# Bias table in 32-row blocks, a smaller scratch and mask, and a new order of the front loads in a windowed-attention layer on eight cores

## Chip, cores and metric

The kernel runs on the 8 NeuronCores of one Trainium2 chip. Each core computes 2,048 of the 16,384 tokens with 128 tokens of halo on either side; the cores don't talk to each other. The metric is the device time of the slowest core, in microseconds.

## The reference

One encoder layer over x (16384 x 1024, fp32), with all channels in two groups:

```python
h = rmsnorm(x, pre_norm_g)
q, k, v, g_a, u_p, g_p = split(h @ w_in)          # 512, 128, 128, 512, 512, 512 columns
a = banded_attention(q, k, v, rel_bias, sink) * silu(g_a)   # 8 query heads, 2 kv heads, |i - j| <= 128
p = multiscale_pool(u_p, pool_w, pool_scale) * silu(g_p)    # centred means over 2, 4, 8, 16 tokens
x = x + rmsnorm(concat(a, p) @ w_out, post_norm_g)
```

In the attention each block of 128 queries sees 384 keys. To a score comes a bias that depends on key position minus query position alone (32 buckets per head), and pairs further apart than 128 are masked with -1e30. A learned sink logit per head joins the softmax's sum.

## The kernel before

**Stages.** A core has 18 token tiles e of 128 tokens (16 and the two of the halo). For each: the load of x, `xq.e` (ScalarE: sum of squares), `xr.e` (GpSimd: 1 / root), `xs.e` (VectorE, for e < 10: scaled to bf16), `xt.e` (TensorE: eight transposes, VectorE: copy to `hT`). From `hT` TensorE projects, in segments of 512 tokens: `k.i`, `v.i`, `q.s.c`, `u.s.c`, `ga.s.c`, `gp.s.c`. The first q segment is done in four jobs `qj.0` to `qj.3`, each with a quarter of the contraction, so that it can follow the weights as they land. `qk.b.c` are the scores of query block b for two heads (c and 4 + c): TensorE multiplies, VectorE adds the bias `B` and takes the row maximum in one pass (L820), ScalarE takes the exponent (L748). `pt`/`dt` turn the result (TensorE or DMA), `pv` multiplies by v, `on`/`ot` normalise and turn, `oh.t.half` is the output product, whose squares ScalarE sums (L756); `sr.t`, `of.t`, `rs.t` (GpSimd, VectorE, GpSimd) are the second norm and the residual, `st.t` the store. `warm.n.i` are n filler matmuls of 128 columns.

**Order.** One list, ORDER_TEXT, is the order of the work of all engines: each engine walks it and issues, for every token, what is its own. Engines are in order, so what stands ahead in the list on the same engine is done ahead. TensorE's results go through a ring of five PSUM banks, assigned from the list.

**Loads.** SyncE issues nearly all transfers, all on one queue, and walks the same list. W_in comes in 18 jobs of 512 KB (kv: 0 and 1, q: 2 to 5, u: 6 to 9, ga: 10 to 13, gp: 14 to 17); `cast.j` scales a job to bf16 on GpSimd and ScalarE. Jobs 0 to 9 go to areas that are not needed yet (`os`, `Wout_b`, `G`), the other loads to six slots (`slots`). Ahead of the list SyncE issues x tiles 0 to 3, jobs 0 and 1, x tile 4, jobs 2 to 5, x tile 5; later ones wait for their slot. ScalarE issues the small ones: gains, relative bias, onehot table, sink rows, mask rows.

**Bias table.** TensorE multiplies the 32-bucket table (tiled to 128 rows: 16 copies of 8 heads) with a onehot table in fp32 (L506), ScalarE copies the middle of the result (L690) between columns of -1e30 set by GpSimd, and the 128 rows of 512 are written to a scratch in DRAM (L693). Once it is there, eight loads, one per head, make the Toeplitz table `B`: partition p reads 384 values from column p on, 8 partitions from each of the 16 copies. SyncE waits for the scratch at token `xs.2` and loads heads 0, 4, 1, 5 there, and heads 2, 6, 3, 7 at `xs.3`, followed by jobs 6 to 9 and `poolw`. VectorE waits for the first four at its first score and for the others at its third (`qk.0.2`). The token `bias` on GpSimd waits for sink and mask rows, makes the mask `mneg` (L934) and copies the sink values to the edge columns of `B`.

**End.** At `qk.15.3` ScalarE takes one square root (L751) that makes it load the table for it; token tile 15's norm is finished on ScalarE and VectorE.

Of the kernel before, what the change touches and what calls it, by code (L numbers as in the profile page):

```python
# [75 lines left out]
qk.1.1 pt.0.3 wa.0.0.0 cast.10 cast.11 cast.12 yt.0.0 u.0.1 pt.1.0 wa.0.1.0 wa.0.1.1 on.0 cast.13 pv.0.2  # L76
qk.1.2 yt.0.1 wa.0.2.0 wa.0.2.1 pv.0.3 wa.0.2.2 u.0.2 u.0.3 k.2
qk.1.3 ga.0.0
qk.2.0 cast.14 ga.0.1 cast.15 wout.0 gate.ga.0.0 cast.16 pt.1.1 cast.17 wout.1
qk.2.1 pt.1.2 yt.0.2 ga.0.2 wa.0.3.0 pt.1.3 ga.0.3 pt.2.0 gp.0.0 gate.ga.0.1 gate.ga.0.2 pv.1.0 pv.1.1  # L80
qk.2.2 post.0.0 gate.ga.0.3 gp.0.1 wa.0.3.1 wa.0.3.2 wa.0.3.3 gate.gp.0.0
qk.2.3 post.0.1 pp.0.0 gate.gp.0.1 yt.0.3 pp.0.1 uc.1 wout.2 pv.1.2 pv.1.3 v.2 wa.1.0.0 on.1 u.1.0 wout.3
# [157 lines left out]


# [50 lines left out]
def build_nc():  # L292
# [119 lines left out]
    def sp_program():  # L412
# [45 lines left out]
        for i in range(4):  # L458
            load(i)
        for i in range(2):  # L460
            load_w_in(i, early[i], f"lw{i}")
        load(4)
        for i in range(2, 6):
            load_w_in(i, early[i], f"lw{i}")
        load(5)
        for tok in ORDER:
# [8 lines left out]
            elif tok[0] == "ld":  # L475
                t = tok[1]
                sp.wait_ge(sig[f"os{t % 2}"], 16 * (t // 2 + 1))
                load(LOAD_NO["rs", t] + NSLOT)
            elif tok in LOAD_NO and tok[0] != "rs":
                i = LOAD_NO[tok]  # L480
                if i + NSLOT < len(LOADS):
# [3 lines left out]
                if tok == ("xs", 2):  # L485
                    sp.wait_ge(sig["scr"], 16)
                    for h in (0, 4, 1, 5):
                        load_bias(h)
                if tok == ("xs", 3):
                    for h in (2, 6, 3, 7):  # L490
                        load_bias(h)
                    for i in range(6, EARLY):
                        load_w_in(i, early[i], f"lw{i}")
                    sp.dma_start(out=poolw_f, in_=poolw_d.rearrange("g c d -> c g d")).then_inc(sig["ld_late"], 16)
# [596 lines left out]
```

## Time and profile before

| | |
|---|---|
| time, median of 3 runs (lowest to highest) | 274.54 us (273.95 to 274.9) |
| the profiled execution: its time | 274.84 us |
| its span, core 2, the slowest (cores: 269.1 to 273.7) | 273.7 us |
| busy: TensorE, VectorE, ScalarE, GpSimd | 249.6, 179.8, 180.1, 147.8 us |
| start of TensorE's first matmul | 10.4 us |
| chain that ended last, share of TensorE | 75% |

The profile is one execution; its times count from the first instruction of core 2. The time of the execution is 1.1 us more than the span.

### The profile page before, as it was taken

The page shows a single profiled execution, that of the slowest core. Times are in us where ns is not written, and L with a number is a line of the kernel's source. Part 1 is how long each engine was busy: PE and PEld are TensorE (multiplying, and loading weights), DVE is VectorE, ACT ScalarE, POOL GpSimd, SP SyncE. Part 2 cuts the span into 40 slices and gives each one's busy share as a digit, 9 for nine tenths or more (in the row PEclk, how much of TensorE's full clock was granted, in tenths as well). Part 3 has the DMA queues.
Part 4 walks back from the last instruction along what each step waited for, and adds up shares of the span by engine and source line. Part 5 has one row for each costly group of instructions (what it writes and reads, how often), then busy time and mean ns, then how long its engine had stood idle before and what let it go on. Part 6 is the DMA issues. An engine that isn't in the chain of part 4 may idle for free.

```text
span 273.7 us, 7552 instructions; the slowest of 8 cores (269.1 to 273.7 us)
## 1 busy us (share of the span) xinstructions
PE 249.6 (91%) x2042; PEld 146.6 (54%) x2042; DVE 179.8 (66%) x454; ACT 180.1 (66%) x462; POOL 147.8 (54%) x200
## 2 busy tenths in 40 slices
PE   0487989999999999999989999999999999998971
PEld 0275574655565545556566766765455565455540
DVE  5252246676696677676576656787675587896655
ACT  2655657996965595774596777576695586775722
POOL 2355325478865787583088691516097176215483
PEclk9999999999999999999999999999999999999997
DMA  5999999966598839749853969999864467799425
GB/s 149 287 331 305 266 247 348 319 212 192 136 319 276 186 82 250 151 97 184 231 72 79 138 215 187 209 148 201 220 153 70 108 164 79 209 186 229 149 117 190
DMA packets 55271, 52.63 MB, mean 192 GB/s; under 512 B 40448, under 2 KB 43168, under 8 KB 55232
## 3 DMA queue, kind: packets, MB, share of 16 engines
q1 hardware_dynamic: 54272, 51.65, 76.2%
q10 hardware_dynamic: 960, 0.51, 0.6%
q8 instruction: 18, 0.29, 0.5%
q14 instruction: 21, 0.17, 0.4%
HBM read 34.06 MB, written 8.65 MB: 156 GB/s over the span
## 4 chain that ended last, share of the span: by engine, by line
PE 75%; DMA 9%; issue 5%; DVE 4%; ACT 2%; POOL 2%; ACTq 0%; SPq 0%; DVEq 0%; POOLq 0%
PE ring L575 32%; PE ring L662 15%; PE sS L604 6%; PE ob L627 4%; DMA sb_PT<-sb_P 3%; DMA sb_upT<-onehot 3%; PE ring L542 3%; PE ring L551 3%; PE ring L563 3%; DMA y<-sb_slots 2%; PE ring L531 2%; PE ring L614 2%; PE ob L579 1%; PE ring L635 1%; PE ring L645 1%
## 5 line engine op out<-in xcount | busy, mean ns | idle before, releaser
L575 PE MATMUL ring<-sb_hT,sb_Win_b 128*128 128x512 bf16 (+4 forms) x608 | 111.6, 334 | 0.9 <-DVE sb_hT L786 0.8
L748 ACT ACTIVATE sb_P<-sb_sc,sb_nm 128x385 bf16<-128x385 f32 x128 | 78.0, 611 | 44.0 <-DVE sb_nm L820 26.4
L820 DVE CUSTOM_DVE_ANT_0 sb_sc<-sS,sb_B 128x385 f32<-128x385 f32 x128 | 66.6, 555 | 28.2 <-PE sS L604 14.8
L575 PEld LDWEIGHTS ring<-sb_hT,sb_Win_b 128*128 128x128 bf16 x608 | 53.6, 98 | 46.8 <-issue 2.5
L662 PE MATMUL ring<-sb_Wout_b,sb_G 128*128 128x512 bf16 x256 | 60.0, 379 | 0.1
L662 PEld LDWEIGHTS ring<-sb_Wout_b,sb_G 128*128 128x128 bf16 x256 | 24.2, 98 | 26.5 <-issue 1.0
L1020 POOL TENSOR_TENSOR sb_slots<-sb_os,sb_slots 128x1024 f32<-128x1024 f32 x14 | 33.3, 2392 | 2.7 <-DVE sb_os L883 2.7
L918 POOL TENSOR_SCALAR sb_r<-sb_ms 128x1 f32<-128x1 f32 x15 | 4.5, 302 | 50.7 <-ACT sb_junk L756 50.4
L604 PE MATMUL sS<-sb_kz,sb_qT 128*128 128x384 bf16 x128 | 31.8, 327 | 0.0
L756 ACT ACTIVATE sb_junk<-ring 128x512 bf16<-128x512 f32 x32 | 18.8, 589 | 11.4 <-PE ring L662 10.8
L683 ACT ACTIVATE sb_junk<-sb_slots 128x1024 bf16<-128x1024 f32 x18 | 19.0, 1055 | 9.4 <-DMA sb_slots<-x_ext 9.1
L883 DVE SCALAR_TENSOR_TENSOR sb_os<-ring,sb_rstd,sb_gpost 128x512 f32<-128x512 f32 x30 | 21.1, 745 | 6.1 <-POOL sb_rstd L920 6.1
L748 ACT ACTIVATION_READ_ACCUMULATOR sb_P<-sb_sc,sb_nm 128x1 f32 x128 | 24.1, 188 | 0.0
L982 POOL TENSOR_TENSOR sb_ta<-sb_upT 128x527 f32<-128x527 f32 x16 | 17.5, 1096 | 11.7 <-ACT sb_upT L735 10.3
L727 ACT ACTIVATE sb_tt<-ring 128x512 f32<-128x512 f32 x32 | 18.8, 586 | 6.5 <-PE ring L575 3.5
L796 DVE SCALAR_TENSOR_TENSOR sb_G<-sb_tt,ring 128x512 bf16<-128x512 f32 x32 | 21.3, 681 | 1.9 <-ACT sb_tt L727 1.9
L912 POOL TENSOR_SCALAR sb_r<-sb_ms 128x1 f32<-128x1 f32 x18 | 4.5, 250 | 33.1 <-ACT sb_junk L683 32.7
L779 DVE TENSOR_SCALAR sb_xb<-sb_slots,sb_rstd 128x1024 bf16<-128x1024 f32 x10 | 7.8, 784 | 17.5 <-POOL sb_rstd L914 11.9
L627 PEld LDWEIGHTS ob<-sb_v,sb_PT 128*128 128x128 bf16 x384 | 16.3, 98 | 5.4 <-issue 0.5
L627 PE MATMUL ob<-sb_v,sb_PT 128*128 128x64 bf16 x384 | 18.2, 193 | 0.3 <-DVE sb_onorm L849 0.3
L849 DVE TENSOR_TENSOR sb_onorm<-ob,sb_rden 128x512 bf16<-128x512 f32 x16 | 11.1, 692 | 10.9 <-PE sS L604 3.2
L786 DVE COPY sb_hT<-ring 128x1024 bf16<-128x1024 bf16 x18 | 12.2, 687 | 7.6 <-PE ring L531 7.6
(94 smaller groups left out, 331.2 us busy)
## 6 DMA issues: line engine op xcount, KB each, us to landing
sb_slots<-x_ext SPq DMA_DIRECT2D x34, 512.0 KB, 5.7
y<-sb_slots SPq DMA_DIRECT2D x14, 512.0 KB, 4.1
sb_slots<-w_in SPq DMA_DIRECT2D x8, 512.0 KB, 12.5
sb_slots<-w_out SPq DMA_DIRECT2D x8, 512.0 KB, 5.4
sb_Wout_b<-w_in SPq DMA_DIRECT2D x4, 512.0 KB, 13.4
sb_G<-w_in SPq DMA_DIRECT2D x4, 512.0 KB, 13.2
sb_B<-tab_scr SPq DMA_DIRECT2D x8, 192.0 KB, 12.8
sb_os<-w_in SPq DMA_DIRECT2D x2, 512.0 KB, 12.1
```

Of the source, the lines that this page charges most:

```text
L575: m = pe.matmul(bank(tok)[:, off:off + m_], lhsT=Win_b[:, dk, wcol:wcol + 128], rhs=hT[:, dk, col:col + m_], start=(dk == 0), stop=(dk == 7))
L604: m = pe.matmul(sS[:, g, 1 - g:385 - g], lhsT=qT[s % 2][:, c, (b % 4) * 128:(b % 4 + 1) * 128], rhs=kz[:, g, b * 128:b * 128 + 384], start ...
L627: m = pe.matmul(ob[:, h * 64:(h + 1) * 64], lhsT=PT[:, (n - 1) % NPT, 3 * g + j, :], rhs=v[:, (b + j) % RING_V, 64 * g:64 * g + 64], start ...
L662: m = pe.matmul(bank(tok), lhsT=lhs, rhs=Wout_b[:, ek, half * 512:(half + 1) * 512], start=(ek == 4), stop=(ek == 3))
L683: act.activation(out=junk[:], in_=slot(("xs", e)), func=AF.Square, scale=1.0 / 32.0, accum_out=ms[:, e:e + 1]).then_inc(sig["act_sq"], 1)
L727: act.activation(out=tt[:, (n - 1) % 2, :], in_=bank(tok), func=AF.Tanh, scale=0.5).then_inc(sig["act_tanh"], 1)
L748: act.activation(out=P[:, (n - 1) % 3, 31 + 385 * g:416 + 385 * g], in_=sc[:, g, :], func=AF.Exp, bias=nm[:, g:g + 1], scale=-1.0, accum_o ...
L756: act.activation(out=junk[:, 0:512], in_=bank(tok), func=AF.Square, scale=1.0 / 32.0, accum_out=ms2[:, t, half:half + 1]).then_inc(sig["ac ...
L796: dve.scalar_tensor_tensor(out=G[s % 2][:, c + (4 if which == "gp" else 0), :], in0=tt[:, (n - 1) % 2, :], scalar=1.0, in1=bank(tok[1:]), ...
L820: dve.tensor_tensor_reduce(out=sc[:, g, :], in0=sS[:, g, 0:385], in1=B[:, 4 * g + c, ::-1], scale=-1.0, scalar=3e38, op0=ALU.add, op1=ALU. ...
L883: dve.scalar_tensor_tensor(out=os_[:, t % 2, cols], in0=bank(("oh", t, half)), scalar=rstd2[:, t:t + 1], in1=gpost[:, cols], op0=ALU.mult, ...
L1020: pool.tensor_tensor(out=slot(tok), in0=os_[:, t % 2, :], in1=slot(tok), op=ALU.add).then_inc(sig["pool_res"], 1)
```

## The change

1. The relative bias is tiled to 32 rows and not 128 (4 copies of 8 heads, heads in the order 0, 1, 4, 5, 2, 3, 6, 7). The fp32 product has 32 rows, the scratch 4 copies.
2. `B` is loaded in eight blocks of 32 partitions x 4 heads x 288 columns: block i takes rows 32 (i mod 4) on and the four heads of k = i // 4, all from copy i mod 4. The columns that aren't loaded are masked; VectorE sets all of `B` to -1e30 at its start. `B` has 386 columns and another order of heads, and the score pass reads it with that.
3. The mask rows are one row of 1 KB; GpSimd sets the area to 1.0 first, and ScalarE waits for that.
4. The front loads have a list of their own, FRONT_TEXT, in which bias blocks, x tiles 6 to 9, jobs 6 to 9 and `poolw` are mixed.
5. ORDER_TEXT is new ahead of `qk.3.2` and from `qk.12.0` on; between them it is the same. The token `bias` stands behind `xr.0`, `xq.4` ahead of the casts, `xt.4` ahead of `k.0`, `xq.7` to `xq.9` around `q.0.3` ahead of `k.1`.
6. The single square root is taken behind the square of `oh.14.0` and not at `qk.15.3`.

```diff
-xq.0 xs.0 xq.1 warm.8.0 xs.1 xs.2 xt.0 xq.2 xq.3 xt.1 xr.0 xr.1 xr.2 xr.3 cast.0 xs.3 xt.2 xt.3 xq.4 warm.8.1 warm.8.2 cast.1 xr.4 cast.2 warm.8.3
-    xs.4 k.0 v.0 xt.4 qj.0 bias qj.1 xs.5 qj.2 cast.3 cast.4 cast.5 xq.5 xq.6 qj.3 xs.6 xr.5 xr.6 xr.7 xr.8 q.0.0 q.0.1 q.0.2 xt.5 warm.8.4 xq.7 xt.6 xs.7
-    k.1 xq.8 xq.9 warm.8.5 warm.12.6 xs.8 v.1 warm.12.7 xt.7 xt.8
-qk.0.0 xr.9 q.0.3 q.1.0
-qk.0.1 q.1.1 xs.9 pt.0.0
-qk.0.2 q.1.2 cast.6 pt.0.1 cast.7 xt.9 pv.0.0 pt.0.2 cast.8 cast.9
-qk.0.3 q.1.3 pv.0.1
-qk.1.0 uh edge u.0.0
+warm.8.0 xs.0 xs.1 xs.2 xq.0 xr.0 bias xr.1 xr.2 xr.3 xr.4 xt.0 xs.3 xt.1 xq.1 xt.2 xq.2 xq.3 xt.3 warm.8.1 xq.4 warm.8.2 warm.8.3 cast.0 cast.1
+    cast.2 warm.8.4 xs.4 xt.4 cast.3 k.0 cast.4 cast.5 v.0 qj.0 qj.1 xr.5 xs.5 xr.6 xs.6 qj.2 qj.3 xq.5 xq.6 q.0.0 xr.7 warm.8.5 q.0.1 q.0.2 xt.5 xt.6
+    xq.7 xq.8 q.0.3 warm.12.6 xq.9 k.1 warm.12.7 xs.7 xs.8 v.1 xt.7 xt.8
+qk.0.0 q.1.0 xr.8 q.1.1
+qk.0.1 xr.9 pt.0.0 cast.6
+qk.0.2 q.1.2 xs.9 cast.7 cast.8 cast.9
+qk.0.3 pv.0.0 q.1.3 pt.0.1 pt.0.2
+qk.1.0 u.0.0 uh pv.0.1 edge cast.10 cast.11 wa.0.0.0 xt.9 pv.0.2 pt.0.3 u.0.1 yt.0.0
...
-qk.15.1 ot.13 oh.12.1 of.11 dt.14.3 pv.14.0 pt.15.0 sr.13 pv.14.1 pv.14.2 pv.14.3
-qk.15.2 oh.13.0 rs.12 on.14 rs.13 pt.15.1
-qk.15.3 st.10 sr.14 ot.14 ld.9 st.11 of.12 of.13 pv.15.0 oh.13.1 st.12 oi.14.0 oi.14.1 st.13 st.14 oh.14.0 pt.15.2 pt.15.3 oh.14.1 on.15 pv.15.1
-    pv.15.2 pv.15.3 oi.15.0 ot.15 of.14 of.15 rs.14 rs.15 oi.15.1 sr.15 oh.15.0 oh.15.1 st.15
+qk.15.1 rs.11 ot.13 of.11 sr.13 oh.12.1 pv.14.0 dt.14.3
+qk.15.2 st.10 pv.14.1 pt.15.0 pt.15.1 of.12 oh.13.0 pv.14.2 pv.14.3 ld.9 on.14 oh.13.1
+qk.15.3 st.11 st.12 oi.14.0 st.13 ot.14 rs.12 rs.13 of.13 pv.15.0 pv.15.1 oi.14.1 pt.15.2 oh.14.0 sr.14 st.14 st.15 pt.15.3 on.15 oh.14.1 rs.14
+    pv.15.2 pv.15.3 oi.15.0 ot.15 oi.15.1 oh.15.0 oh.15.1 of.14 of.15 sr.15 rs.15
...
+FRONT_TEXT = """
+slot.0 slot.1 slot.2 slot.3 slot.4 early.0 early.1 early.2 early.3 early.4 early.5 slot.5 slot.6 slot.7 bias.0 slot.8 bias.1 bias.2 slot.9 bias.3
+    bias.4 bias.5 bias.6 early.6 early.7 bias.7 early.8 early.9 poolw.0
+"""
...
-        def load_bias(h):
-
-            sp.dma_start(out=B[:, h, h // 4:h // 4 + 384], in_=bass.AP(tab_scr.tensor, h * 512, [[TAB_COPY + 8, 16], [1, 8], [1, 384]])).then_inc(sig[f"hank{h % 4 // 2}"], 16)
+        def load_bias(i):
+
+            k, rows = i // 4, i % 4 * 32
+            c0 = 96 - rows
+            sp.dma_start(out=B[rows:rows + 32, 4 * k:4 * k + 4, 1 + c0:1 + c0 + 288],
+                         in_=bass.AP(tab_scr.tensor, (i % 4) * TAB_COPY + k * 2048 + 96, [[1, 32], [512, 4], [1, 288]])).then_inc(sig[f"hank{k}"], 16)
...
+            elif kind == "bias":
+                sp.wait_ge(sig["scr"], 16)
+                sp.wait_ge(sig["dve_b"], 1)
+                load_bias(i)
...
-        pe.matmul(ring[:, 0, :], lhsT=relb, rhs=ohs, start=True, stop=True).then_inc(sig["pe_group"], 1)
+        pe.matmul(ring[0:32, 0, :], lhsT=relb, rhs=ohs, start=True, stop=True).then_inc(sig["pe_group"], 1)
...
-        act.dma_start(out=mrow1, in_=kmask_ends_d[:, :, :]).then_inc(sig["ld_sink"], 16)
+        act.wait_ge(sig["pool_mrow"], 1)
+        act.dma_start(out=mrow1[0:1], in_=kmask_ends_d[:, :, :]).then_inc(sig["ld_sink"], 16)
...
-                if tok == ("qk", 15, 3):
-                    act.activation(out=std15[:], in_=rstd[:, 0:1], func=AF.Sqrt).then_inc(sig["act_root"], 1)
...
+                if tok == ("oh", 14, 0):
+                    act.activation(out=std15[:], in_=rstd[:, 0:1], func=AF.Sqrt).then_inc(sig["act_root"], 1)
...
+        dve.memset(B[:], NEG).then_inc(sig["dve_b"], 1)
...
-                    dve.tensor_tensor_reduce(out=sc[:, g, :], in0=sS[:, g, 0:385], in1=B[:, 4 * g + c, ::-1], scale=-1.0, scalar=3e38,
+                    dve.tensor_tensor_reduce(out=sc[:, g, :], in0=sS[:, g, 0:385], in1=B[:, 4 * (c // 2) + 2 * g + c % 2, 1 - g:386 - g][:, ::-1], scale=-1.0, scalar=3e38,
...
+        pool.memset(mrow1, 1.0).then_inc(sig["pool_mrow"], 1)
```

## Rows read from the trace of the kernel before

**Rows 1.** Table of stretches: busy us (instructions) by engine, clock, DMA share, GB/s.
```profile
10.40:42.00 31.60, 27.34 (x247) 19.49 (x248) 12.46 (x18) 18.16 (x34) 13.18 (x28) 1.00 1.00 290
32.00:42.00 10.00, 8.16 (x108) 6.64 (x107) 5.31 (x8) 6.02 (x12) 2.87 (x7) 1.00 1.05 247
42.00:240.00 198.00, 196.78 (x1588) 113.42 (x1587) 139.39 (x376) 141.52 (x373) 115.89 (x143) 1.00 0.76 180
240.00:268.00 28.00, 25.49 (x210) 13.68 (x208) 20.33 (x52) 15.79 (x49) 14.18 (x15) 1.00 0.70 172
```

**Rows 2.** Chain of waits, front: start us, us, what.
```profile
10.39 2.04 PE ring L506 x2
...
18.13 2.56 PE ob L579 x24
20.69 1.99 PE ring L542 x8
22.67 1.79 PE ring L551 x32
...
26.32 7.07 PE ring L563 x32
...
33.83 0.45 PE ob L579 x8
...
36.79 1.16 ACT sb_junk L683 x2
...
41.88 1.89 PE ring L575 x8
```

**Rows 3.** TensorE's waits, 10.5 to 42: us, times, longest.
```profile
PE ring L563 <- DVE sb_hT L786: 1.4, 1, 1.4
```

**Rows 4.** Load issues: duration ns, first and last start us; KB, us to landing.
```profile
12.58 4.98 SPq L427 DMA_DIRECT2D sb_slots<-x_ext  x4
...
sb_slots<-x_ext SPq DMA_DIRECT2D x1, 512.0 KB, 15.9
...
sb_slots<-x_ext SPq DMA_DIRECT2D x2, 512.0 KB, 17.6
...
L439 SPq DMA_DIRECT2D sb_B<-tab_scr x8: 631/684/1473, 21.8 to 28.5; - x8
...
sb_B<-tab_scr SPq DMA_DIRECT2D x1, 192.0 KB, 10.8
...
sb_B<-tab_scr SPq DMA_DIRECT2D x1, 192.0 KB, 13.9
...
L418 SPq DMA_DIRECT2D sb_G<-w_in x4: 1037/1706/2161, 30.0 to 34.7; - x4
...
sb_G<-w_in SPq DMA_DIRECT2D x1, 512.0 KB, 12.9
...
sb_sinkb<-attn_sink_rows ACTq DMA_DIRECT2D x1, 4.0 KB, 9.2
```

**Rows 5.** Timeline of the front: start us, us, engine, line.
```profile
4.12 1.98 DVE L769 MEMSET sb_kz<- 64x2304 bf16 x1 [0.54 <-issue]
...
9.87 0.22 POOL L912 TENSOR_SCALAR sb_r<-sb_ms 128x1 f32<-128x1 f32 x1 [1.20 <-ACT sb_junk L683]
10.24 0.57 POOL L914 TENSOR_TENSOR sb_rstd<-sb_r,sb_nhalf 128x1 f32<-128x1 f32 x1
...
21.10 0.72 POOL L934 TENSOR_SCALAR sb_mneg<-sb_tb 128x256 bf16<-128x256 f32 x1
```

**Rows 6.** Timeline of the tail.
```profile
257.47 1.28 ACT L751 ACT_TABLE_LOAD   x1
...
261.72 0.49 PE L614 MATMUL ring<-sb_ident,sb_P 128*128 128x128 bf16 x6 [1.25 <-DVE sb_os L883]
...
263.23 0.60 ACT L756 ACTIVATE sb_junk<-ring 128x512 bf16<-128x512 f32 x1 [2.25 <-PE ring L662]
...
265.45 0.30 POOL L918 TENSOR_SCALAR sb_r<-sb_ms 128x1 f32<-128x1 f32 x1
```

More of the change, by code:

```diff
@@ L74 @@
-qk.0.3 q.1.3 pv.0.1
-qk.1.0 uh edge u.0.0
[L76 to L82, printed above, removed]
@@ new lines @@
+qk.0.0 q.1.0 xr.8 q.1.1
[3 more added lines that the diff above has]
+qk.1.0 u.0.0 uh pv.0.1 edge cast.10 cast.11 wa.0.0.0 xt.9 pv.0.2 pt.0.3 u.0.1 yt.0.0
+qk.1.1 cast.12 pv.0.3 u.0.2
+qk.1.2 wa.0.1.0 wa.0.1.1 cast.13 yt.0.1 k.2 pt.1.0
+qk.1.3 pt.1.1 wa.0.2.0 cast.14 wa.0.2.1 wa.0.2.2 cast.15 u.0.3 cast.16 cast.17 pt.1.2
+qk.2.0 ga.0.0 ga.0.1 on.0 yt.0.2 wout.0
+qk.2.1 wa.0.3.0 ga.0.2 ga.0.3 gate.ga.0.0 gate.ga.0.1 pt.1.3 pt.2.0 pt.2.1 wa.0.3.1 wa.0.3.2 pv.1.0 pv.1.1
@@ L85 @@
+qk.2.2 gp.0.0 post.0.0 gp.0.1 pv.1.2 gate.ga.0.2 gate.ga.0.3 gate.gp.0.0 gate.gp.0.1 wa.0.3.3
+qk.2.3 u.1.0 post.0.1 yt.0.3 pv.1.3 uc.1 pp.0.0 gp.0.2 pp.0.1 wout.1 v.2 on.1
+qk.3.0 wout.2 wout.3 wout.4 post.0.2 dt.3.0 dt.3.1 pv.2.0 pt.2.2 pt.2.3 pv.2.1
+qk.3.1 wa.1.0.0 wa.1.1.0 wa.1.1.1 yt.1.0 u.1.1 gp.0.3 gate.gp.0.2 gate.gp.0.3 ot.0 pv.2.2 on.2 u.1.2 pv.2.3
 qk.3.2 ga.1.0 pp.0.2 ga.1.1 yt.1.1 xq.10 post.0.3 wout.5 wa.1.2.0 ot.1 pv.3.0 pv.3.1 wa.1.2.1 wa.1.2.2 gate.ga.1.0
@@ L239 @@
 LOAD_NO = {t: i for i, t in enumerate(LOADS)}
+FRONT_TEXT = """
+slot.0 slot.1 slot.2 slot.3 slot.4 early.0 early.1 early.2 early.3 early.4 early.5 slot.5 slot.6 slot.7 bias.0 slot.8 bias.1 bias.2 slot.9 bias.3
+    bias.4 bias.5 bias.6 early.6 early.7 bias.7 early.8 early.9 poolw.0
+"""
+FRONT = [token(word) for word in FRONT_TEXT.split()]
+N_FRONT = sum(kind == "slot" for kind, i in FRONT)
 def slot_freed(tok):
@@ L456, in store @@
             sp.dma_start(out=y_d[t * 128:(t + 1) * 128, 512:1024], in_=src[:, 512:1024]).then_inc(sig[f"oh{t % 2}"], 16)
[L458 to L465, printed above, removed]
+        for kind, i in FRONT:
+            if kind == "slot":
+                if i >= NSLOT:
+                    for name, n in slot_freed(LOADS[i - NSLOT]):
+                        sp.wait_ge(sig[name], n)
+                load(i)
+            elif kind == "early":
+                load_w_in(i, early[i], f"lw{i}")
+            elif kind == "bias":
+                sp.wait_ge(sig["scr"], 16)
+                sp.wait_ge(sig["dve_b"], 1)
+                load_bias(i)
+            elif kind == "poolw":
+                sp.dma_start(out=poolw_f, in_=poolw_d.rearrange("g c d -> c g d")).then_inc(sig["ld_late"], 16)
         for tok in ORDER:
@@ L484, in sp_program @@
                     load(i + NSLOT)
[L485 to L494, printed above, removed]
                 if tok == ("cast", NJOB - 1):
@@ L689, in act_program @@
                     act.wait_ge(sig["pe_group"], 1)
-                    act.copy(out=tab[:, 127:384], in_=ring[:, 0, 127:384]).then_inc(sig["act_tab"], 1)
+                    act.copy(out=tab[:, 127:384], in_=ring[0:32, 0, 127:384]).then_inc(sig["act_tab"], 1)
                     act.wait_ge(sig["pool_tab"], 2)
                     act.wait_ge(sig["act_tab"], 1)
-                    act.dma_start(out=bass.AP(tab_scr.tensor, 0, [[TAB_COPY, 16], [512, 8], [1, 512]]), in_=tab).then_inc(sig["scr"], 16)
+                    act.dma_start(out=bass.AP(tab_scr.tensor, 0, [[TAB_COPY, 4], [512, 8], [1, 512]]), in_=tab).then_inc(sig["scr"], 16)
             elif kind == "cast" and "act" in CAST_BY[tok[1]]:
@@ L933, in pool_program @@
                 pool.wait_ge(sig["ld_sink"], 32)
+                pool.wait_ge(sig["pool_mrow"], 1)
                 pool.tensor_scalar(out=mneg[:], in0=mrow1, scalar1=-1.0, scalar2=-NEG, op0=ALU.add, op1=ALU.mult).then_inc(sig["pool_mneg"], 1)
-                pool.tensor_copy(out=B[:, 0:4, 384:385], in_=sinkb[:, 0:4].unsqueeze(2)).then_inc(sig["pool_bias"], 1)
-                pool.tensor_copy(out=B[:, 4:8, 0:1], in_=sinkb[:, 4:8].unsqueeze(2)).then_inc(sig["pool_bias"], 1)
+                pool.wait_ge(sig["dve_b"], 1)
+                pool.tensor_copy(out=B[:].rearrange("p (k g c) w -> p k g c w", k=2, g=2)[:, :, 0, :, 385], in_=sinkb[:, 0:4].rearrange("p (k c) -> p k c", k=2)).then_inc(sig["pool_bias"], 1)
+                pool.tensor_copy(out=B[:].rearrange("p (k g c) w -> p k g c w", k=2, g=2)[:, :, 1, :, 0], in_=sinkb[:, 4:8].rearrange("p (k c) -> p k c", k=2)).then_inc(sig["pool_bias"], 1)
             elif kind == "edge":
@@ L1063 @@
         "w_in": np.ascontiguousarray(np.asarray(w_in, np.float32).reshape(D, D_IN)),
-        "rel_bias_x16": np.ascontiguousarray(np.tile(np.asarray(rel_bias, np.float32), (1, 16))),
+        "rel_bias_x4": np.ascontiguousarray(np.tile(np.asarray(rel_bias, np.float32)[:, [0, 1, 4, 5, 2, 3, 6, 7]], (1, 4))),
         "onehot": _onehot_table(),
@@ L1077 @@
         km = mask_full[lo:lo + EXT]
-        ends = np.ones((128, 2, 128), np.float32)
+        ends = np.ones((1, 2, 128), np.float32)
         ends[0, 0] = km[:128]
```

44 lines of the change are left out of this document (21 added, 23 removed).

## Prediction

> **What bounds the kernel now.** I read the busy shares of the page first: TensorE is busy for 249.6 of the 273.7 us. The table of stretches [rows 1] says where the other 24 us lie: 10.4 before its first matmul, 4.3 between 10.4 and 42 (27.34 busy of 31.60), 1.2 in the 198 us up to 240, 2.5 from there to 268, and the 5.7 behind its last matmul. In the same rows the DMA share is 1.00 up to 42: the front is one full transfer stream beside a short list of work. The time can fall only by what TensorE's queue gains ahead of 42 us, and by what the tail gains; what lies between is a full queue, shifted as a whole. The chain of waits [rows 2] gives the steps of the front in order, TensorE's waits [rows 3] its longest gap there, and the load issues [rows 4] the stream: time of issue plus time to landing.
>
> **The stream now.** By [rows 4], `xs.5` lands at 12.6 + 15.9 = 28.5. `xs.8` is the last issue of the same group, which ends at 17.56, so it starts near 16.4 and lands near 34.0: three x tiles in 5.5 us, 1.83 each. The first head's bias lands at 21.8 + 10.8 = 32.6, the last at 28.5 + 13.9 = 42.4. Seven heads and two x tiles lie between: (9.8 - 3.66) / 7 = 0.88 us a head, an estimate. W_in job 9 lands at 34.7 + 12.9 = 47.6, so jobs 6 to 9 take 1.3 each.
>
> **Bytes taken out.** The mask rows shrink from 128 KB to 1, the relative bias from 16 to 4, the scratch write from 256 to 64: 331 KB, at an x tile's rate (512 KB in 1.83 us) 1.2 us, all ahead of `xs.5`. A bias load has 128 rows to fetch as before, of 1,152 bytes and not 1,536. The trace has no transfer out of one copy into 32 partitions. By its bytes one costs 0.88 x 0.75 = 0.66 us, by its count of rows 0.88. I take 0.8, nearer to the count, since [rows 1] show that the stretch of the bias loads runs below the rate of the whole front (247 against 290 GB/s), and keep both ends for the range.
>
> By these prices: `xs.5` 28.5 - 1.2 = 27.3; `xs.8`, now behind load 0, 34.0 - 1.2 + 0.8 = 33.6; loads 1 and 2 at 35.2, `xs.9` 37.0, load 3 37.8, loads 4 to 6 at 40.2, jobs 6 and 7 at 42.8, load 7 at 43.6, jobs 8 and 9 at 46.2 (now 47.6). SyncE stands in front of load 0 until the scratch is written, at 21.8 now [rows 4]; the stream then holds some ten us of earlier tiles, so the halt opens no hole, and the issues queued behind it (`xs.8`, the loads, jobs 6 to 9, `poolw`) land in the stream's own order.
>
> **A rule against the blocks.** The rows just named have the bias loads slow. The Trainium skill ("SBUF — State Buffer", The DMA port swizzle) says that 32 neighbouring partitions reach 8 of the 16 ports, with a limit near 218 GB/s. By it a block of 147 KB takes 0.68 us, an estimate from the page; at the stretch's 247 GB/s it takes 0.60. The sum stays either way; what the rule would add is a reason why a block may take longer than its bytes, which rival B prices from rows.
>
> **Added work ahead of the first tiles.** VectorE clears `B` (3,088 columns) behind the two clears of `kz`, 1.98 us for 2,304 columns [rows 5]: at that rate 2.65 us, 6.1 to 8.8, and its first `xs` moves by some 0.2. Nothing waits for that: TensorE is in the fp32 product until 12.43 [rows 2].
> GpSimd gets the `bias` step ahead of `xr.1`. It waits for the sink rows, issued at 2.5 and landed 9.2 later, 11.7 [rows 4]; then comes the mask, 0.72 [rows 5], and two small copies, 1.2 with the gaps. Behind it are queued `xr.1` to `xr.4`. `xr.1`, at 9.87 now, starts near 12.9, and each takes 0.95 (9.87 to 10.81, [rows 5]), so `xr.3` ends at 15.9. VectorE's `xs.3` (0.75, behind another pass of 0.7) then ends at 17.2 and `xt.3` on TensorE at 18.35; now it ends at 18.13, where the fillers start [rows 2]. 0.2 us lost, because the fp32 product keeps TensorE away anyway. Were that cover gone, the step would cost the full 3.
>
> **The order of the front on TensorE.** Now, behind `xt.3`: 24 fillers 2.56, `k.0` 1.99, `v.0` 1.79, `xt.4` and the gap of 1.4 [rows 3] up to 26.32, `qj` 7.07, end 33.39 [rows 2]; that leaves 0.46 for `xt.4`. In the new order x tile 4 is loaded and squared before the casts, eight fillers more (0.45 at the rate of 33.83, [rows 2]; 0.86 at the rate of the 24) and `xt.4` stand ahead of `k.0`, and the gap goes: 2.56 + 0.45 + 0.46 + 1.99 + 1.79 + 7.07 = 14.3, from 18.35 to 32.7, 0.7 earlier. The weights don't bind: the fourth `qj` job starts at 30.9, four us behind the landing of its tile, which stands ahead of `xs.5` in the stream (27.3).
> Behind `qj`: fillers 0.45, `xt.5` and `xt.6` 0.9, fillers 0.65, `k.1` 1.05 (from 34.9, when `hT` 6 is there), fillers 0.65, `v.1` 1.0, `xt.7` and `xt.8` 0.9, so 38.5; then VectorE's copy 0.7 and the steps between, and `q.1.0` starts at 39.6. Now it starts at 41.88, since `xq.8` stands behind the copies of `k.1` on ScalarE, and the chain `xq.8`, `xr.8`, `xs.8`, `xt.8`, `hT` runs openly from 36.79 [rows 2]. In the new order `xq.8` stands ahead of `q.0.3` and `k.1`, and with its tile there at 33.6 it starts near 34.9, behind `q.0.2` and `xq.7`. The same steps, 5.1 us, are then over at 40.0 at the latest, and 0.4 of them are waits for TensorE's own queue. **Front: 2.3 us**, 0.7 from the gap ahead of `qj` and 1.6 from the open chain.
> Two tests stand behind it. VectorE needs loads 0 to 3 at 39.5, landed 37.8, and loads 4 to 7 at `qk.0.2`, which comes two projections, one pair of scores and one turn after `q.1.0`: 39.6 + 3.5 + 0.4 + 0.3 + 0.4 = 44.2, landed 43.6. The slack is 0.6 us where it was about 4. `u.0.0` comes near 49, and job 9 lands at 46.2.
>
> **The tail.** Behind the exponents of `qk.15.3` ScalarE loads the square-root table at 257.47 for 1.28 us, takes one root, 0.20, and only then squares `oh.13.1` [rows 6]. From there go `sr.13` on GpSimd, `of.13` on VectorE, and TensorE, which idles 1.25 us until VectorE has got so far, at 261.72 [rows 6]. The change puts load and root behind the square of `oh.14.0`, where ScalarE idles 2.25 us [rows 6], enough for 1.48. The gain is TensorE's 1.25; the 5.7 us behind the last matmul stay. The many moves of the last four blocks change no count of instructions; their bounds are nothing and the 2.5 us of idle time in [rows 1]. **Tail: 1.2 us.**
> ScalarE goes on 1.28 us after the start of the load. The Trainium skill ("ScalarE: Activation LUTs", What ACT_TABLE_LOAD costs) gives the same 1.28 and a drain of 1.38 beside it, of which the trace has no sign. By the page the move would be worth up to 2.7 and the time 269.6; by the row 1.5 at most.
>
> **Sum.** 2.3 + 1.2 = 3.5 us off the profiled execution's 274.84 gives 271.3; that execution is 0.3 above the median of 274.54, so against the median it is 271.0.
>
> **Rivals.** A measurement of this kernel can tell about 0.3% (0.8 us) from no change.
> *A, half of it.* Only one of the two places pays. For: `sr.14` is queued behind two long adds on GpSimd until 265.45 [rows 6], so the tail may keep its length however early the square is; and the front's later tiles are still fed by a full stream. Against: TensorE's waits of both places are in the trace. Front alone 272.2, tail alone 273.3.
> *B, the blocks are slow: slower than before.* All 32 rows of a block read one stretch of one copy, where a head's load read 16 copies, and land in a quarter of the partitions. If a block costs twice a head's 0.88, 1.8 us, load 7 lands at 43.6 + 8 x 1.0 = 51.6, 7.4 after its use; VectorE's queue stands at `qk.0.2`, and TensorE's next scores behind it: 278.4. It decides from (0.6 + 3.5) / 8 = 0.5 us over my price, 1.3 us a block. Against: a head's load is slow for its bytes already, and the count of rows is the same.
> *C, more than forecast.* All 4.3 us of idle time between 10.4 and 42 and the 2.5 of the tail go: 267.7. Against: the gaps around `xt.1` to `xt.3` grow by the late `xr.1`.
> *D, nothing.* The gaps come back at `qk.0.2`, by a load 7 some 2 us late (1.1 us a block), and the tail keeps its length: 273.7 to 275.4.
>
> **Chances.** The forecast (270.0 to 272.0) 0.42, A 0.20, C 0.12, D 0.14, B 0.12. Faster than 273.7: forecast, A, C and a little of D's neighbourhood, 0.75; within 0.3% 0.13; slower 0.12. The range goes from 268.2 (most of C) to 274.6 (most of D) and leaves out B and the ends of C and D.
>
> **What would show it.** `xr.1` near 12.9 and `xt.3` ending near 18.3; no wait of TensorE between `v.0` and the `qj` jobs, which start near 25.6; `q.1.0` near 39.6; the last `B` load landed near 43.6 with no wait of VectorE at its fifth score pass; blocks at 0.66 to 0.9 us; no table load between the last exponent and the next square; under 0.5 us of idle time on TensorE near 260. It is wrong if `qk.0.2` waits for `B`, if a block takes over 1.3 us, if TensorE idles more than now in 12 to 20 us, or if the table load holds the square of `oh.14.1`.

## The result, and the profile after

The changed kernel takes 270.65 us (median of 4 runs, 269.97 to 271.66), the kernel before on the same chip 274.72 (273.95 to 275.16): ratio 0.985, 95% interval 0.9815 to 0.9889, some 4 us less (3.0 to 5.1 by the interval). The forecast was 271.0. The profiled execution took 271.18, its span is 269.9 on core 5, the slowest.

The table of stretches of core 5 (columns as in [rows 1], which are of core 2):

```profile
10.40:42.00 31.60, 28.17 (x253) 19.77 (x252) 12.86 (x21) 19.56 (x38) 14.62 (x29) 1.00 1.02 282
32.00:42.00 10.00, 9.07 (x107) 6.81 (x106) 5.82 (x11) 7.43 (x16) 2.85 (x7) 1.00 1.06 234
42.00:240.00 198.00, 195.50 (x1592) 113.00 (x1591) 138.72 (x373) 140.00 (x371) 114.95 (x142) 1.00 0.76 177
240.00:268.00 28.00, 24.19 (x206) 13.22 (x202) 23.06 (x56) 16.33 (x49) 16.08 (x16) 1.00 0.68 199
```

TensorE idles 3.4 us between 10.4 and 42, where it was 4.3. In the last row TensorE's work ends ahead of 268: the last matmul ends at 264.46, and up to there some 0.3 us are idle in place of 2.5. Between the two there is no gain: core 5 idles 2.5 us where core 2 did 1.2 before, and on the mean of the cores the way from the first `q.1.0` to the first score pass of `qk.12.0` takes 168.2 us in both kernels. The bytes are fewer and the stream runs no faster (234 against 247 GB/s from 32 to 42 us).

The chain of waits of the front, to be read against [rows 2]:

```profile
3.38 9.24 DMA sb_tb<-kmask_ends
...
16.77 0.56 DVE sb_hT L794
...
17.45 0.76 DVE sb_xb L787
...
18.35 1.01 PE ring L537 x8
19.36 3.35 PE ob L585 x32
22.71 0.45 PE ring L537 x8
23.16 1.73 PE ring L548 x8
24.89 1.79 PE ring L557 x32
26.67 5.62 PE ring L569 x26
...
33.83 1.17 ACT sb_junk L690 x2
...
39.70 0.70 DVE sb_hT L794
...
40.65 3.61 PE ring L581 x16
```

The chain begins with the landing of a mask row of 1 KB, 9.24 us after its issue; up to then the step `bias` holds GpSimd. `qj` starts at 26.67 by this chain (26.51 by the timeline), no earlier than before (26.32, core 2). `q.1.0` starts at 40.65, before at 41.88. TensorE's waits of 10.5 to 42 have lost the one on line 563 of [rows 3]; of the 2.9 us on line 537, 2.5 lie ahead of 18.4, between the x tiles 0 to 3:

```profile
PE ring L537 <- DVE sb_xb L787: 2.9, 4, 1.8
PE ring L581 <- DVE sb_hT L794: 0.5, 1, 0.5
```

The eight block loads (duration in ns, first and last start in us), and their time from issue to landing; of before in [rows 4]:

```profile
L448 SPq DMA_DIRECT2D sb_B<-tab_scr x8: 330/430/1848, 23.4 to 31.3; - x8
...
DMA to landing us min/median/max: 7.8/10.0/13.7
```

The last block lands at 31.3 + 13.7 = 45.0, before its use at 46.2. The timeline of core 5, front and tail, for [rows 5, 6]:

```profile
6.69 2.63 DVE L777 MEMSET sb_B<- 128x3088 f32 x1 [0.59 <-issue]
...
12.84 0.40 POOL L944 TENSOR_SCALAR sb_mneg<-sb_tb 128x256 bf16<-128x256 f32 x1 [3.78 <-DMA sb_tb<-kmask_ends]
...
13.70 0.22 POOL L921 TENSOR_SCALAR sb_r<-sb_ms 128x1 f32<-128x1 f32 x1
```

```profile
255.04 0.60 ACT L761 ACTIVATE sb_junk<-ring 128x512 bf16<-128x512 f32 x1 [1.39 <-PE ring L668]
...
258.99 1.03 PE L668 MATMUL ring<-sb_Wout_b,sb_G 128*128 128x512 bf16 x4
...
259.68 1.28 ACT L765 ACT_TABLE_LOAD   x1
260.97 0.20 ACT L765 ACTIVATE sb_std<-sb_rstd 128x1 f32<-128x1 f32 x1
261.08 0.58 ACT L761 ACTIVATE sb_junk<-ring 128x512 bf16<-128x512 f32 x1
261.49 0.38 PE L641 MATMUL ring<-sb_ident,sb_onorm 128*128 128x128 bf16 x4 [0.20 <-DVE sb_onorm L857]
...
261.92 0.30 POOL L927 TENSOR_SCALAR sb_r<-sb_ms 128x1 f32<-128x1 f32 x1 [0.39 <-ACT sb_junk L761]
263.75 0.60 ACT L761 ACTIVATE sb_junk<-ring 128x512 bf16<-128x512 f32 x1 [2.00 <-PE ring L668]
```

The first row is the square of `oh.13.1`; in the new list it stands ahead of the exponents of `qk.15.3`. These end at 257.28 with no table load behind them. Where the load now stands, TensorE waits for nothing of it, but the square of `oh.14.1` does: its products (second row) end at 260.02, and it starts behind load and root at 261.08, with no idle time of ScalarE ahead of it on any of the eight cores. `sr.14` waits for that square and starts at 261.92, with GpSimd idle for 0.39 ahead of it; before, it stood queued until 265.45.

### The profile page after: what moved, and what is told of

The parts are those of the page before. It is cut to its first block, busy times and chain, and to the rows that moved or that the text cites. A ratio compares the mean times of both kernels' runs of the same rounds, so it can differ in the third digit from the quotient of the medians.

```text
span 269.9 us, 7572 instructions; the slowest of 8 cores (266.5 to 269.9 us)
## 1 busy us (share of the span) xinstructions
PE 248.3 (92%) x2042; PEld 146.3 (54%) x2042; DVE 183.0 (68%) x455; ACT 180.5 (67%) x462; POOL 148.0 (55%) x201
## 4 chain that ended last, share of the span: by engine, by line
PE 83%; DMA 6%; issue 3%; DVE 2%; ACT 1%; POOL 1%; ACTq 1%; DVEq 0%; POOLq 0%; SPq 0%
PE ring L581 35%; PE ring L668 20%; PE sS L610 7%; PE ob L633 4%; DMA sb_tb<-kmask_ends 4%; DMA sb_PT<-sb_P 3%; PE ring L557 3%; PE ring L548 3%; PE ring L537 2%; PE ring L569 2%; PE ring L620 2%; PE ring L641 1%; PE ob L585 1%; PE ring L651 1%; POOL sb_rstd L923 1%
## 5 line engine op out<-in xcount | busy, mean ns | idle before, releaser
L755 ACT ACTIVATE sb_P<-sb_sc,sb_nm 128x385 bf16<-128x385 f32 x128 | 78.2, 612 | 38.9 <-DVE sb_nm L828 29.9
L1031 POOL TENSOR_TENSOR sb_slots<-sb_os,sb_slots 128x1024 f32<-128x1024 f32 x14 | 33.3, 2392 | 0.0
L927 POOL TENSOR_SCALAR sb_r<-sb_ms 128x1 f32<-128x1 f32 x15 | 4.5, 300 | 49.4 <-ACT sb_junk L761 49.2
L921 POOL TENSOR_SCALAR sb_r<-sb_ms 128x1 f32<-128x1 f32 x18 | 5.2, 291 | 29.4 <-ACT sb_junk L690 28.9
L633 PE MATMUL ob<-sb_v,sb_PT 128*128 128x64 bf16 x384 | 19.0, 193 | 0.3
L537 PE MATMUL ring<-sb_ident,sb_xb 128*128 128x128 bf16 x144 | 12.3, 239 | 4.4 <-DVE sb_xb L787 3.5
```

What stands on the lines that cost most here:

```text
L633: m = pe.matmul(ob[:, h * 64:(h + 1) * 64], lhsT=PT[:, (n - 1) % NPT, 3 * g + j, :], rhs=v[:, (b + j) % RING_V, 64 * g:64 * g + 64], start ...
L755: act.activation(out=P[:, (n - 1) % 3, 31 + 385 * g:416 + 385 * g], in_=sc[:, g, :], func=AF.Exp, bias=nm[:, g:g + 1], scale=-1.0, accum_o ...
L1031: pool.tensor_tensor(out=slot(tok), in0=os_[:, t % 2, :], in1=slot(tok), op=ALU.add).then_inc(sig["pool_res"], 1)
```

## The experiments

Since cores differ by some 3 us among themselves, I read five places in the trace of every kernel on all eight cores and took the mean: the first matmul of `qj`, that of `q.1.0`, VectorE's first score pass of `qk.0.2` (which needs the last of the table), its first of `qk.12.0` (where the new tail order begins), and the end of TensorE's last matmul. "Tail" is the last less the one before. Ratios are to the kernel before, from runs on the same chip, with 95% intervals.

| kernel | ratio | `qj` | `q.1.0` | `qk.0.2` | `qk.12.0` | last | tail |
|---|---|---|---|---|---|---|---|
| before | 1 | 25.4 | 41.3 | 46.7 | 209.6 | 266.1 | 56.5 |
| changed | 0.9852 (0.9815 to 0.9889) | 25.6 | 39.9 | 45.4 | 208.1 | 262.6 | 54.5 |
| e1 old tail | 0.9960 (0.9938 to 0.9981) | 25.9 | 40.3 | 45.9 | 207.9 | 264.2 | 56.3 |
| e2 new tail alone | 0.9933 (0.9909 to 0.9956) | 25.7 | 41.6 | 46.6 | 209.4 | 264.2 | 54.8 |
| e3 root alone | 0.9978 (0.9954 to 1.0003) | 25.4 | 42.0 | 47.1 | 210.5 | 265.7 | 55.2 |
| e7 root back | 0.9883 (0.9856 to 0.9910) | 25.9 | 40.3 | 45.8 | 208.6 | 263.1 | 54.5 |
| e4 orders alone | 0.9950 (0.9920 to 0.9979) | 27.3 | 41.6 | 48.6 | 211.6 | 266.4 | 54.8 |
| e5 table alone | 0.9966 (0.9930 to 1.0001) | 25.9 | 41.7 | 46.8 | 210.1 | 266.4 | 56.3 |
| e6 `bias` later | 0.9841 (0.9802 to 0.9880) | 24.6 | 40.3 | 46.1 | 208.4 | 262.8 | 54.4 |
| e8 last block late | 1.0031 (1.0003 to 1.0059) | 25.9 | 40.2 | 49.6 | 213.5 | 267.9 | 54.4 |
| e9 tile 8 first | 0.9863 (0.9833 to 0.9892) | 25.5 | 39.8 | 45.7 | 208.0 | 262.4 | 54.4 |
| e10 fewer fillers | 0.9853 (0.9826 to 0.9880) | 25.4 | 40.0 | 45.8 | 208.7 | 263.1 | 54.4 |
| e11 `bias` later, tile 8 first | 0.9851 (0.9823 to 0.9878) | 23.7 | 38.9 | 45.4 | 207.8 | 262.2 | 54.4 |
| e12 all three | 0.9830 (0.9801 to 0.9858) | 23.7 | 38.8 | 45.3 | 207.9 | 262.3 | 54.4 |

Kernels with the same front differ by up to 0.4 us at `q.1.0`, and before, e2 and e3 by 0.7; smaller differences in these columns aren't read, but the tails of one order agree within 0.4. There is one trace of each kernel, and they come from more than one chip: the kernel before took 274.7 us beside the changed kernel, 275.5 beside e1, e2, e3 and e7, 276.4 beside e4, e5, e6 and e8, and 275.7 beside the last four. The other columns are not corrected for that and can be off by a microsecond against the ratios; a tail, a difference within one trace, is not.

**e1, e2, e3, e7: front against tail, order against root.** e1 is the changed kernel with the old list from `qk.12.0` on and the root at its old place; e2 the kernel before with the new list there and the root moved; e3 the kernel before with the root alone moved; e7 the changed kernel with the root alone put back.

```diff
-                if tok == ("qk", 15, 3):
-                    act.activation(out=std15[:], in_=rstd[:, 0:1], func=AF.Sqrt).then_inc(sig["act_root"], 1)
...
+                if tok == ("oh", 14, 0):
+                    act.activation(out=std15[:], in_=rstd[:, 0:1], func=AF.Sqrt).then_inc(sig["act_root"], 1)
```

This is e3; e7 is its reverse on the changed kernel; e1 and e2 add the lines of the list below:

```diff
-qk.12.1 wa.3.3.2 ot.10 oh.8.1 wa.3.3.3 dt.12.1 ga.3.2 ot.11
-qk.12.2 sr.9 gate.ga.3.1 v.4
...
+qk.12.2 sr.9 gate.ga.3.1 v.4 dt.12.2
```

> The changed kernel with the order of the last four blocks and the place of the square root as before; table, loads and front order stay changed. Read from the two traces: the first score pass starts 1.4 us earlier on the mean of eight cores, the last matmul 3.5 us earlier. If front and tail add up, this kernel gains the front's share alone, 1.4 to 1.9 us (ratio 0.993 to 0.995). By the recorded prediction it would be 2.3 us (0.992). Rival: the tail's gain is only possible behind the new front, then this kernel shows it too and stands at 0.986.

> The kernel before with the changed kernel's order from qk.12.0 on and its place of the square root. If the tail's gain stands alone: 1.9 to 2.1 us, ratio 0.992 to 0.993, and TensorE idle under 0.6 us from 240 to its last matmul. By the recorded prediction 1.2 us (0.9955).

> The kernel before with nothing changed but the place of the square root (behind the square of oh.14.0). Theory: the table load in front of the square of oh.13.1 is the whole of TensorE's 1.25 us wait, so 1.2 us, ratio 0.9955. Rival: the wait only moves (pt.15.3 or the squares behind the load), then 0 to 0.4 us, and the order of the blocks is what gains.

> The changed kernel with nothing undone but the place of the square root (back at qk.15.3). If the load is what held the tail: the gain shrinks by 1.2 us, ratio to before 0.990. Rival, the order of the blocks gains by itself and has other squares behind the load: within 0.3 us of the changed kernel, 0.986.

By the last matmul, e1 and e2 take 1.9 us each off the 266.1, and both together 3.5; by the ratios it is 1.1 and 1.8 us, and 4.1 together. Both intervals exclude 1, so each place pays without the other; whether they pay equally stays open. In e1 the stall is back, with the table load ahead of it. TensorE's waits of core 5 of e1 from 240 on, and then its timeline:

```profile
PE ring L620 <- DVE sb_os L891: 1.2, 1, 1.2
```

```profile
254.21 1.28 ACT L758 ACT_TABLE_LOAD   x1
255.51 0.20 ACT L758 ACTIVATE sb_std<-sb_rstd 128x1 f32<-128x1 f32 x1
255.62 0.58 ACT L763 ACTIVATE sb_junk<-ring 128x512 bf16<-128x512 f32 x1
...
258.46 0.49 PE L620 MATMUL ring<-sb_ident,sb_P 128*128 128x128 bf16 x6 [1.24 <-DVE sb_os L891]
```

e3 shortens the tail from 56.5 to 55.2, the 1.25 us of the forecast; its ratio, 0.9978, can't be told from 1, so this is read from the trace alone. But e7, with the root at the old place in the new order, has the same tail as the changed kernel, 54.5. Its ratio, 0.9883, lies between what I expected of the two explanations (0.990 and 0.986), and its front came 0.4 to 0.5 us later; the tail decides. On its core 5 the load (first row, the timeline) is followed by no wait of TensorE but for one of 0.3 (second row, TensorE's waits from 236):

```profile
253.76 1.28 ACT L758 ACT_TABLE_LOAD   x1
```

```profile
PE ring L641 <- DVE sb_onorm L857: 0.3, 1, 0.3
```

So the new order alone gives 2.0 and the move of the root nothing on top of it: either edit removes the same stall. The new list does it by its place for `oh.13.1`, ahead of `qk.15.3`: the square that the load held up before is over when the load comes. Of the 2.0, 1.4 is idle time of TensorE (2.2 to 0.8, mean of the cores). The other 0.6 is busy time, with the same number of TensorE's instructions in the stretch (419); no run shows what shortens it.

**e4, e5: table against order.** e4 is the kernel before with both new lists and the root moved, but the old table, scratch and mask rows, the loads being those of heads; e5 is the changed kernel with all lists and the root of before.

```diff
+        for kind, i in FRONT:
...
+            elif kind == "bias":
+                sp.wait_ge(sig["scr"], 16)
+                load_bias((0, 4, 1, 5, 2, 6, 3, 7)[i])
```

```diff
-qk.0.0 q.1.0 xr.8 q.1.1
...
+qk.0.0 xr.9 q.0.3 q.1.0
```

> All new orders (work and front loads) and the new place of the root, but the table of before: 16 copies, 256 KB of scratch, 128 KB of mask, one load of 192 KB per head in the places of the blocks, no clear of B. If the bytes pay for the front: it loses the 1.2 us that the 331 KB were priced at, ratio to before 0.989 to 0.990. Rival: orders alone gain and the bytes are hidden, 0.985 to 0.987.

> Table, scratch and mask of the change (blocks of 32 rows, clear of B), but the order of work, the order of the front loads and the place of the root as before. If the bytes count by themselves: x tile 8 lands 1.2 us earlier, but xq.8 stands behind the copies of k.1 on ScalarE, which are not earlier; gain 0 to 0.5 us (0.998 to 1.0). Rival: blocks cost more than heads, slower by up to 1 us (1.004).

Neither half is seen to pay by itself in the front: `q.1.0` comes at 41.6 and 41.7, against 41.3 before and 39.9 in the changed kernel. By its ratio e4 gains 1.4 us, less than its tail alone, and the interval of e5 reaches 1. The new order with the old table is worse further on: `qk.0.2` 1.9 us later than before, and `qk.12.0` 2.0, which its own tail of 54.8 just makes good by the last matmul (266.4 against 266.1). Its core 3 shows why (VectorE's and TensorE's waits up to 52):

```profile
DVE sb_sc L823 <- DMA sb_B<-tab_scr: 2.3, 1, 2.3
```

```profile
PE ring L534 <- DVE sb_xb L782: 4.7, 4, 3.5
PE sS L607 <- DVE sb_nm L823: 1.5, 2, 1.2
```

The table is waited for at the fifth score pass (on seven of the eight cores, 0.8 to 2.7 us), and the step `bias`, now early, waits for 128 KB of mask rows: it starts at 14.07 on this core. The small table is what lets the new order pay. It gives nothing in the old order, which is held by its own sequence: e5 has the wait of 1.4 us on `qj` still, and its tile 8 lands at 34.4 (mean) while `xq.8` starts at 36.6, behind the copies of `k.1`, with ScalarE never idle ahead of it.

**e8: the price of a late block.** The last block's load stands behind jobs 8, 9 and `poolw`.

```diff
-    bias.4 bias.5 bias.6 early.6 early.7 bias.7 early.8 early.9 poolw.0
+    bias.4 bias.5 bias.6 early.6 early.7 early.8 early.9 poolw.0 bias.7
```

> The changed kernel with bias load 7 as the last of the front loads, behind jobs 8 and 9 and poolw. It lands near 48.5 where the trace of the changed kernel has 45.05, and its first reader qk.0.2 scores at 46.2. Theory (a late block stops VectorE and with it TensorE one for one): 2.0 to 2.3 us slower than the changed kernel (0.993). Rival: TensorE has q.1.3 and u.0.0 to do meanwhile and hides it, under 0.5 us (0.986).

All eight cores wait, 3.0 to 4.9 us each at the longest. Core 6's waits between 38 and 60:

```profile
DVE sb_sc L828 <- DMA sb_B<-tab_scr: 4.3, 1, 4.3
PE sS L610 <- DVE sb_nm L828: 3.5, 2, 3.2
```

The load is issued at 35.3 and lands 13.7 later; the fifth score pass moves by 4.2 (mean) and the last matmul by 5.3, 4.9 by the ratios. That is more than twice the 2.0 to 2.3 that I expected, and more than the pass itself moved; where the last microsecond comes from stays open. So this landing is on the path, with a slack of about a microsecond in the changed kernel and no cover behind it.

**e6, e9, e11: what bounds the front now.** e6 puts `bias` behind `xr.4`; e9 issues x tile 8 ahead of SyncE's halt for the scratch; e11 does both.

```diff
-warm.8.0 xs.0 xs.1 xs.2 xq.0 xr.0 bias xr.1 xr.2 xr.3 xr.4 xt.0 xs.3
+warm.8.0 xs.0 xs.1 xs.2 xq.0 xr.0 xr.1 xr.2 xr.3 xr.4 bias xt.0 xs.3
```

```diff
-slot.5 slot.6 slot.7 bias.0 slot.8 bias.1
+slot.5 slot.6 slot.7 slot.8 bias.0 bias.1
```

> The changed kernel with the token bias behind xr.4 and not behind xr.0. In the changed kernel's trace the step waits on GpSimd for the mask row until 12.8, xr.1 starts at 13.7 and xt.3 ends at 19.36. Theory: this wait sets the start of the 32 fillers and with them all of the front, so without it xt.3 ends near 18.1 and the time falls by 0.8 to 1.2 us (ratio to before 0.981 to 0.983). Rival: the casts of job 0 or the open chain of xq.8 hold the front then, and the gain is under 0.3 us (0.985).

> The changed kernel with x tile 8's load issued ahead of SyncE's wait for the scratch, not behind bias load 0. Theory (front bound by x tile 8's late landing): the tile is issued near 18 us and lands in the stream's order near 32, 1.5 us earlier; xq.8 then starts when xq.7 is over (34.3 at the latest) and not at 35.1, q.1.0 starts 0.5 to 1 us earlier than the changed kernel's mean of 39.9, and the time falls by up to that: ratio 0.982 to 0.985. Rival (ScalarE's own queue binds, q.0.0 to q.0.2 and xq.7 ahead of xq.8): q.1.0 stays within 0.2 us of 39.9 and the ratio stays at 0.985.

> The changed kernel with both the step `bias` behind xr.4 and x tile 8's load ahead of the wait for the scratch. Theory (the late bias step alone gave qj 1.0 us and q.1.0 nothing, since x tile 8 came late): with both, qj starts near 24.6 and q.1.0 near 38.9, 1 us earlier than in the changed kernel and the end by the same; ratio 0.981 to 0.982, the best so far. Rival (the stream as a whole binds, tile 9 and the blocks behind it): q.1.0 near 39.9, or a wait for the table or for a weight job of the same size further on, and 0.984 to 0.985.

e6 starts `qj` 1.0 us earlier, and `q.1.0` gains nothing. Its chain on core 5 says what holds it:

```profile
16.81 7.07 DMA tab_scr<-sb_upT
...
24.44 12.95 DMA sb_slots<-x_ext
...
37.53 0.07 ACT sb_junk L690
...
42.61 3.40 PE ring L581 x15
```

The scratch is written, SyncE issues block 0 and then tile 8, and `xq.8` waits for that until 37.5. This core is the latest of the eight, but all of them wait there, 0.3 to 1.5 us: tile 8 lands at 35.0 on the mean, where it is 33.5 in the changed kernel and one core waits. In e9 tile 8 is issued at 16.4 and not 22.4 (means) and still lands at 33.4, not the 1.5 us earlier that I expected, and `q.1.0` doesn't move (39.8): on five cores `xq.8` stands behind `xq.7` and the copies ahead of it, as in the changed kernel. The blocks, all one tile later, are waited for by up to 1.3 us on three cores. With both edits (e11) tile 8 lands at 33.3, seven cores still wait for it, and `q.1.0` comes at 38.9. Its `qj` starts at 23.7, 0.9 earlier than in e6, for which no run shows a reason. And then `qk.0.2` stays at 45.4: at the fifth score pass four of the eight cores wait for the table, where in the changed kernel none does. Core 2 of e11, VectorE's waits of 38 to 56, then TensorE's up to 50:

```profile
DVE sb_sc L828 <- DMA sb_B<-tab_scr: 3.7, 2, 2.6
```

```profile
PE sS L610 <- DVE sb_nm L828: 1.8, 2, 1.5
```

The table is used earlier and, with tile 8 ahead of it, lands later; the two aren't told apart. By the last matmul 0.4 us is left, and the ratio is that of the changed kernel.

**e10, e12: the fillers.** e10 leaves out one group of eight filler products ahead of `k.0`; e12 does that with e11's two edits.

```diff
-    cast.2 warm.8.4 xs.4 xt.4 cast.3 k.0
+    cast.2 xs.4 xt.4 cast.3 k.0
```

> The changed kernel without one group of eight filler products (0.84 us) ahead of k.0. Theory (TensorE's queue binds up to qj, the later steps are bound by x tile 8 and ScalarE): qj starts up to 0.8 us earlier, q.1.0 at most 0.4 us earlier, ratio 0.984 to 0.985. Rival (the fillers hold the clock): TensorE's granted clock between 22 and 33 falls below 1.00, the jobs of qj take longer than 5.6 us, and q.1.0 comes later than 39.9. Rival (a full queue): q.1.0 0.8 us earlier, ratio 0.982.

> As the kernel before it (bias step late, x tile 8 early), and without the eight fillers ahead of k.0. Theory: qj near 23.8; q.1.0 0.2 to 0.5 us earlier than with the two edits alone if TensorE's queue has become the bound, and the table's last load is then waited for at the fifth score pass by up to 0.5 us; ratio 0.980 to 0.982. Rival: the clock gate or the weights of qj take the 0.8 us back, and it equals the kernel with two edits within 0.1%.

The chain of e10 on core 5:

```profile
19.51 2.56 PE ob L585 x24
22.07 0.85 PE ring L537 x8
22.93 1.78 PE ring L548 x8
24.70 1.79 PE ring L557 x32
26.49 5.63 PE ring L569 x26
```

The fillers took 0.84 (3.35 for 32, 105 ns each), and without them `xt.4` takes 0.85 in place of 0.45 and `k.0` 0.05 more: half comes back. `qj` gains 0.2, `q.1.0` nothing. e12 is the fastest of all by its ratio, 0.983, but its interval overlaps the changed kernel's, and its last matmul is 0.3 us ahead of the changed kernel's: no version is shown to beat it.

## Why the prediction was right, and where it wasn't

**The sum.** 3.5 us on TensorE's queue was forecast, and by the last matmul it is 3.5 (266.1 to 262.6); by the time of the slowest core it is 4.1. The terms behind it weren't: the front was put at 2.3 and gave 1.4 (`q.1.0` 41.3 to 39.9; 1.5 at `qk.12.0`), the tail at 1.2 and gave 2.0. Two errors of 0.8 to 0.9 cancel: that the sum came out exact is luck. Two of the four signs that I named for being wrong came true as well. TensorE idles more than before between 12 and 20 us (2.5 against 1.0 on the two cores, 2.5 against 1.5 on the mean), and the table load holds the square of `oh.14.1`. The first cost the gain ahead of `qj`, the second cost TensorE nothing.

**`bias` ahead of `xr.1`: the term that was mis-sized.** The step was put at the sink rows' landing, 11.7. It waits for the mask row too, the last of the small transfers that ScalarE issues first: at 3.38, right behind the sink rows, and it landed at 12.62. ScalarE's new wait for GpSimd delays nothing there, as the mask rows of before were issued at 3.38 on this core too. I had counted its bytes as gone and forgotten its landing. `xr.1` started at 13.7 (forecast 12.9) and `xt.3` ended at 19.36 (18.35), 1.2 us later than before and not 0.2: the cover by the fp32 product was shorter than the delay. e6 prices it at 1.0 us of `qj`.

**The fillers and the gap.** The gap of 1.4 ahead of `qj` went, as forecast. But the eight added fillers ran at 105 ns, the rate of the 24 ahead of them (0.84; I took 0.45, with 0.86 named as the other end), and `xt.3` was late. By my terms `qj` should start at 25.6 and started at 26.5 on the slowest core; the 0.7 gain ahead of `qj` wasn't there. The mean of the cores says the same (25.4 to 25.6).

**The open chain.** `xq.8` started at 35.08, forecast 34.9, behind `xq.7` and not for want of its tile. From there to `q.1.0` it took 5.6 us, where 5.1 was the most I allowed. The 0.5 is `xr.8`: its first step takes 0.70 where it took 0.22, see below. The other gain of the front, 1.6, held nearly whole: 1.4.

**The stream.** `xs.5` landed at 26.7 (forecast 27.3) and `xs.8` at 33.75 (33.6), load 3 at 38.7 (37.8), load 7 at 45.0 (43.6), job 9 at 47.6 (46.2). Between tile 7 and load 0, both at 31.2, and load 7 lie seven blocks, two tiles and two jobs: (45.0 - 31.2 - 3.66 - 2.6) / 7 = 1.08 us a block, an estimate by the tile and job prices of before. I took 0.8, within bounds of 0.66 and 0.88 that were both too low. The fault lies in the base, not in the blocks. The prices of before were of core 2 alone, whose stream was the fastest of the eight, and I took the 17.6 us of [rows 4], the median of two tiles, for `xs.8`'s own time; it landed at 34.48. From the landing of tile 7 to that of job 9, core 2 took 15.3 us before and 15.2 in the changed kernel. The mean of the cores is 16.9 before, 16.3 in the changed kernel, and 18.7 in e4, which has the same order of loads with heads in place of blocks (16.1 in e6, with blocks and on the chip of e4). So eight blocks took 2.4 us less than eight heads: less tiles and jobs at the prices of before (8.9 us), 7.4 against 9.8, three quarters, like their bytes.

By the Trainium skill ("SBUF — State Buffer", The DMA port swizzle) 32 neighbouring partitions reach 8 of the 16 ports, 0.68 us a block by the estimate from it. 1.08 lies well above that, but in e4 the heads' loads, into all 128 partitions, are as slow for their bytes. So these runs show no price of the ports, nor one of the rows. At 1.08, load 7 was 1.4 late by my schedule; `qk.0.2` was later still, at 46.2 on the same core against a forecast of 44.2, which is why nothing waited. e11 takes that cover away, and the table is waited for.

**The rivals.** A (one place pays) falls with e1 and e2. B (slow blocks decide) falls: a block took 1.08 us and not 1.3, and less than a head's load in the same order. What it said of a late load holds, and e8 shows the price. C (all idle time goes) came true in the tail alone; in the front it fails for the reason given against it, the gaps at `xt.1` to `xt.3`. D is excluded by the interval; its 1.1 us a block is what was measured, but `qk.0.2` came later too, and the tail didn't keep its length.

**The tail.** The stall of 1.25 was the right one and the table load its cause (e1, e3). What the forecast missed is that the reordering removes it alone (e7), and gains 0.7 more. It also took the 2.25 us of idle time behind the square of `oh.14.0` for the place of load and root. In the new order only one group of transposes, `pt.15.3`, lies between the products of `oh.14.0` and `oh.14.1`, the square of `oh.14.0` is over at 259.66 and the products of `oh.14.1` at 260.02, so most of the 1.48 us falls on the next square. `sr.14`, for rival A the sign that the tail would keep its length, waits 0.39 us for that square and no longer for the adds. Behind the load the next activation starts 1.29 us on (259.68 to 260.97), as it did before; the drain that the Trainium skill adds ("ScalarE: Activation LUTs", What ACT_TABLE_LOAD costs) doesn't show here either.

## What to carry to other kernels

A step that is moved ahead brings all its waits with it; take the landing of the last transfer it waits for from the trace, however small that transfer has become, and not from its bytes. Where two or three chains run side by side to one point (here GpSimd's late start, tile 8's landing, the table's landing), an edit to one of them shows nothing: two that are each worth nothing were worth 1.0 us together, until the third held. A sum that comes out right says little about its terms; read them at fixed places of the trace, on all cores. The same goes for prices: those of the stream here came from the one core whose stream was fastest, and made its loads too cheap.
